# A decoder trunk whose pre-norm roots are applied as tiles leave PSUM, with blocks as the outer loop of the first four tiles and GpSimd adding squares

## The diff under test

- The dense block's pre-norm, and both pre-norms of the second layer (`kv`, `b`): the blocks of `h` are scaled by the gain alone and split as soon as each residual block is added. The reciprocal root multiplies the tiles as VectorE takes them out of PSUM (gate, up, ckv, cq, and the rotated key). SiLU then runs on ScalarE in SBUF, and VectorE multiplies gate and up afterwards.
- The first four tiles of each of these stages (two gate and two up tiles; two ckv and two cq tiles) run with the eight blocks as outer loop, and the sum of squares comes after them.
- For five norms (`ao`, `f`, `fo`, `b`, `bo`) GpSimd adds the squares of blocks 0 to 6 into one block, and TensorE multiplies ones with that block and with the last.
- The chunks `dkr` and the second `dq` become one chunk, `dqr`, with two loads; the order of ckv, cq and krope and the places where chunks are split ahead change.

```diff
-    plan += [("dkv", 0, KD * LORA), ("dkr", 0, KD * ROPE), ("dq", 0, KD * 256), ("dq", 1, KD * 128)]
+    plan += [("dkv", 0, KD * LORA), ("dq", 0, KD * 256), ("dqr", 0, KD * (P + ROPE))]
...
-        plan += [("f_g", 2 * j, "A"), ("f_g", 2 * j + 1, "A"), ("f_u", 2 * j, "V"), ("f_u", 2 * j + 1, "V")]
-    plan += [("f_down", m, "A") for m in range(KD)] + [("ckv", m, "A") for m in range(KL)] + [("krope", 0, "V")]
-    plan += [("cq", m, "A") for m in range(KQ)]
+        plan += [("f_g", 2 * j, "V"), ("f_g", 2 * j + 1, "V"), ("f_u", 2 * j, "V"), ("f_u", 2 * j + 1, "V")]
+    plan += [("f_down", m, "A") for m in range(KD)] + [("ckv", m, "V") for m in range(KL)]
+    plan += [("cq", m, "V") for m in range(KQ)] + [("krope", 0, "V")]
...
+ADDED = {name: (i + 1) * (KD - 2) for i, name in enumerate(("ao", "f", "fo", "b", "bo"))}
...
+            def sum_added(name, at=ALL):
+
+                pe.wait_ge(sq_added, ADDED[name])
+                nc.tensor.matmul(banks[6 + NORM[name] % 2][:, at], ones, sq[:, 0, at], start=True, stop=False)
+
             def sum_taken(name):
 
-                for k in range(KD):
-                    pe.wait_ge(sq_ready, SQ[name] + k + 1)
-                    sum_block(name, sq[:, k, :], k)
+                sum_added(name)
+                pe.wait_ge(sq_ready, SQ[name] + KD)
+                sum_block(name, sq[:, KD - 1, :], KD - 1)
...
-                if m:
-                    sum_emptied("ao", "a_out", m - 1, sq[:, m - 1, :])
+            sum_added("ao")
             sum_emptied("ao", "a_out", KD - 1, sq[:, KD - 1, :])
 
             pe.wait_ge(in_const, 16)
+            def blocks_outside(tiles):
+
+                ps = [bank_of(name, m) for name, m, _, _, _, _, _, _ in tiles]
+                for k in range(KD):
+                    for o, (name, m, wc, c0, act, at, ready, keys) in zip(ps, tiles):
+                        pe.wait_ge(act_lo, ready(k))
+                        last = product(o[:, at], [x[:, k, c0:c0 + P] for x in wc], [x[:, k, at] for x in act],
+                                       k == 0, k == KD - 1)
+                        if k == KD - 1:
+                            mark(last, ("tile", TN[(name, m)]), *keys)
+
+            wg, wu = chunk("f_gate", 0), chunk("f_up", 0)
+            blocks_outside([(name, m, wc, P * m, u, ALL, lambda k: PART["f"] + k + 1,
+                             [("chunk", CH[(key, 0)])] if m else [])
+                            for name, key, wc in (("f_g", "f_gate", wg), ("f_u", "f_up", wu)) for m in range(2)])
             sum_taken("f")
-            for j in range(KF // 2):
+            for j in range(1, KF // 2):
                 for name, key in (("f_g", "f_gate"), ("f_u", "f_up")):
                     wc = chunk(key, j)
                     for m in (2 * j, 2 * j + 1):
-                        columns_tile(name, m, wc, P * (m % 2), u, KD, P, *([("chunk", CH[(key, j)])] if m % 2 else []),
-                                     need="f" if (name, m) == ("f_g", 0) else None)
+                        columns_tile(name, m, wc, P * (m % 2), u, KD, P, *([("chunk", CH[(key, j)])] if m % 2 else []))
...
-                if q:
-                    for m in (2 * q - 2, 2 * q - 1):
-                        sum_emptied("fo", "f_down", m, sq[:, m, :])
-            for m in (KD - 2, KD - 1):
-                sum_emptied("fo", "f_down", m, sq[:, m, :])
-
+            sum_added("fo")
+            sum_emptied("fo", "f_down", KD - 1, sq[:, KD - 1, :])
+
+            ub = (ub_hi, ub_lo)
+            wk, wq = chunk("dkv", 0), chunk("dq", 0)
+            blocks_outside([("ckv", m, wk, P * m, u, ALL, lambda k: PART["kv"] + 2 * k + 1,
+                             [("chunk", CH[("dkv", 0)])] if m else []) for m in range(KL)] +
+                           [("cq", m, wq, P * m, ub, REAL, lambda k: PART["kv"] + 2 * k + 2,
+                             [("chunk", CH[("dq", 0)])] if m else []) for m in range(2)])
             sum_taken("b")
-            wc = chunk("dkv", 0)
-            for m in range(KL):
-                columns_tile("ckv", m, wc, P * m, u, KD, P, *([("chunk", CH[("dkv", 0)])] if m else []),
-                             need=None if m else "kv")
-            columns_tile("krope", 0, chunk("dkr", 0), 0, u, KD, QK, ("chunk", CH[("dkr", 0)]))
-            for m in range(KQ):
-                columns_tile("cq", m, chunk("dq", m // 2), P * (m % 2), (ub_hi, ub_lo), KD, P,
-                             *([("chunk", CH[("dq", m // 2)])] if m else []), need=None if m else "b", at=REAL)
-                if m == 0:
-                    for k in range(KL):
-                        sum_emptied("ckv", "ckv", k, sq[:, k, :])
+            (q_hi, r_hi), (q_lo, r_lo) = chunk("dqr", 0)
+            columns_tile("cq", 2, (q_hi, q_lo), 0, ub, KD, P, at=REAL)
+            columns_tile("krope", 0, (r_hi, r_lo), 0, u, KD, QK, ("chunk", CH[("dqr", 0)]))
+            for k in range(KL):
+                pe.wait_ge(latent_sq, k + 1)
+                sum_block("ckv", sq[:, k, :], k)
             for k in range(KQ):
-                sum_emptied("cq", "cq", k, sq[:, KL + k, REAL])
+                pe.wait_ge(latent_sq, KL + k + 1)
+                sum_block("cq", sq[:, KL + k, REAL], k)
...
-                if j:
-                    for m in (2 * j - 2, 2 * j - 1):
-                        sum_emptied("bo", "b_out", m, sq[:, m, REAL])
-            for m in (KD - 2, KD - 1):
-                sum_emptied("bo", "b_out", m, sq[:, m, REAL])
+            sum_added("bo", REAL)
+            sum_emptied("bo", "b_out", KD - 1, sq[:, KD - 1, REAL])
...
+            def add_squares(name, ready, at=ALL):
+
+                for m in range(1, KD - 1):
+                    pool.wait_ge(*ready(m))
+                    if m > 1:
+                        pool.wait_ge(sq_added, ADDED[name] - (KD - 1 - m))
+                    nc.gpsimd.tensor_tensor(sq[:, 0, at], sq[:, 0, at], sq[:, m, at], ALU.add).then_inc(sq_added, 1)
+
+            add_squares("ao", lambda m: (emptied["A"], EMPTIED[TN[("a_out", m)]]))
+            add_squares("f", lambda m: (sq_ready, SQ["f"] + m + 1))
+            add_squares("fo", lambda m: (emptied["A"], EMPTIED[TN[("f_down", m)]]))
+            add_squares("b", lambda m: (sq_ready, SQ["b"] + m + 1))
...
+            add_squares("bo", lambda m: (emptied["A"], EMPTIED[TN[("b_out", m)]]), REAL)
...
+            def split_blocks(parts, after, n):
+
+                for k in range(KD):
+                    act.wait_ge(after, n + k + 1)
+                    for hi, gain, at in parts:
+                        nc.scalar.activation(hi[:, k, at], hT[:, k, at], ACT.Copy, scale=pr(gain, k)).then_inc(act_hi, 1)
+                    nc.scalar.activation(sq[:, k, :], hT[:, k, :], ACT.Square).then_inc(sq_ready, 1)
...
-            squares(res_done, RES["ao"])
+            ahead(CH[("f_gate", 1)])
+            split_blocks([(u_hi, "f_pre", ALL)], res_done, RES["ao"])
             root("f")
-            rounded("f", u_hi, sq, KD)
+            ahead(CH[("f_up", 1)])
             prime(ACT.Silu)
 
             def f_round(m):
-                act.wait_ge(emptied["V"], EMPTIED[TN[("f_u", m)]])
+                act.wait_ge(f_h_done, m + 1)
                 nc.scalar.copy(hid_hi[:, m, :], f_h[:, m % 4, :]).then_inc(fhi_done, 1)
 
             for j in range(KF // 2):
                 ahead(CH[("f_gate", j)] + 2)
                 for m in (2 * j, 2 * j + 1):
-                    if m >= 2:
-                        act.wait_ge(emptied["V"], EMPTIED[TN[("f_u", m - 2)]])
-                    empty("f_g", m, f_silu[:, m % 2, :], ACT.Silu)
+                    act.wait_ge(emptied["V"], EMPTIED[TN[("f_g", m)]])
+                    nc.scalar.activation(f_silu[:, m % 2, :], f_silu[:, m % 2, :], ACT.Silu).then_inc(f_silu_done, 1)
...
-            squares(res_done, RES["fo"])
+            ahead(CH[("dqr", 0)])
+            split_blocks([(u_hi, "kv_norm", ALL), (ub_hi, "b_pre", REAL)], res_done, RES["fo"])
             root("b")
-            rounded("kv", u_hi, sq, KD)
-            rounded("b", ub_hi, mix, KD, REAL)
-            ahead(CH[("dkv", 0)] + 2)
-            for m in range(KL):
-                empty_squared("ckv", m, ckv[:, m, :], sq[:, m, :])
-            ahead(CH[("dkr", 0)] + 2)
-            for m in range(KQ):
-                ahead(CH[("dq", m // 2)] + 2)
-                empty_squared("cq", m, cq[:, m, REAL], sq[:, KL + m, REAL], REAL)
-                if m == 0:
-                    root("ckv")
+            ahead(CH[("ukv", 0)])
+            for n, (src, part) in enumerate([(ckv[:, k, :], ALL) for k in range(KL)] +
+                                          [(cq[:, k, REAL], REAL) for k in range(KQ)]):
+                act.wait_ge(emptied["V"], EMPTIED[TN[("ckv", 0)]] + n)
+                nc.scalar.activation(sq[:, n, part], src, ACT.Square).then_inc(latent_sq, 1)
+            root("ckv")
+            rounded("ckv", ckv_hi, ckv, KL)
+            act.wait_ge(krope_done, 1)
             root("cq")
```

(100 more changed lines are left out.)

## The program it belongs to

```python
def rms_norm(x, gain):
    return x * lax.rsqrt(jnp.mean(x * x, axis=-1, keepdims=True) + RMS_EPS) * gain

# layer 0: recurrent block, then the dense block
mix = rglru_block(rms_norm(h, a_pre_norm), ...)
h = h + rms_norm(mix, a_post_norm)
g, up = split(rms_norm(h, f_pre_norm) @ w_gate_up)      # 1024 -> 2 x 3072
h = h + rms_norm((silu(g) * up) @ w_down, f_post_norm)  # 3072 -> 1024

# layer 1: latent keys and values, attention, then 8 experts
ckv, k_rope = split(rms_norm(h, kv_norm) @ w_dkv, [256])      # 1024 -> 256 + 32
k_nope, v = split(rms_norm(ckv, latent_norm) @ w_ukv)
cq = rms_norm(rms_norm(h, b_pre_norm) @ w_dq, q_norm)         # 1024 -> 384
q = cq @ w_uq
h = h + rms_norm(attention(q, k_nope, rope(k_rope), v) @ w_o, b_post_norm)
h = h + rms_norm(moe_swiglu(rms_norm(h, m_pre_norm), ...), m_post_norm)
```

## The kernel as it stood

| what | value |
|---|---|
| time, median of 3 runs | 1633.96 us (1633.31 to 1634.13) |
| profiled execution, own time | 1633.86 us |
| its span in the profile | 1631.3 us |
| TensorE (PE) busy | 1524.7 us, 93% of the span |
| VectorE (DVE) busy | 1207.1 us, 74% |
| ScalarE (ACT) busy | 1045.7 us, 64% |
| GpSimd (POOL) busy | 30.8 us, 2% |
| chain that ended last | PE 83%, DVE 8%, ACT 5%, issue 3% |
| mean granted clock of TensorE | 0.968 |

### Its profile

The page is one execution under the profiler, slowest core; times in us unless marked ns, Lnnn a source line. Parts: engine busy times, 40 slices in busy tenths (PEclk is TensorE's granted clock), DMA queues, the critical chain, the costliest instruction groups (busy, mean ns, idle before and its releaser), DMA issues.

```text
span 1631.3 us, 22094 instructions
## 1 busy us (share of the span) xinstructions
PE 1524.7 (93%) x8110; PEld 1299.9 (80%) x8110; DVE 1207.1 (74%) x1203; ACT 1045.7 (64%) x1109; POOL 30.8 (2%) x48
## 2 busy tenths in 40 slices
PE   7787999997788859999999999999999999999996
PEld 6787999997676857887887887887887887887884
DVE  6675545436645358978988988988888988888896
ACT  6874444443655246776767776777767777777775
POOL 2000000000200110000000000000000000000000
PEclk9998999998899869999999999999999999999998
DMA  8345455541312229999999999999999999999993
GB/s 262 120 129 165 155 181 169 170 143 56 107 52 78 65 79 340 361 330 355 358 331 358 356 345 342 351 350 347 341 358 343 348 355 340 344 360 341 343 364 126
DMA packets 222352, 424.87 MB, mean 260 GB/s; under 512 B 7760, under 2 KB 76624, under 8 KB 222304
## 3 DMA queue, kind: packets, MB, share of 16 engines
q1 hardware_dynamic: 222128, 423.68, 74.8%
q0 software_dynamic: 176, 0.53, 0.1%
HBM read 423.13 MB, written 1.05 MB: 260 GB/s over the span
## 4 chain that ended last, share of the span: by engine, by line
PE 83%; DVE 8%; ACT 5%; issue 3%; DMA 0%; ACTq 0%; DVEq 0%; SPq 0%
PE bank L401 25%; PE bank L402 24%; PE bank L403 24%; DVE w_lo L1563 2%; PE bank L670 2%; ACT w_hi L1189 2%; PE bank L705 1%; PE bank L422 1%; DVE w_lo L1303 1%; PE bank L651 1%; DVE x_lo L1651 1%; ACT w_hi L939 1%; DVE mix_sq L1317 1%; DVE rstd L1312 1%; PE bank L442 1%
## 5 line engine op out<-in xcount | busy, mean ns | idle before, releaser
L1563 DVE TENSOR_TENSOR w_lo<-raw,w_hi 128x2048 fp32r<-128x2048 f32 x338 | 768.2, 2288 | 143.3 <-ACT w_hi L1189 139.9
L1189 ACT CAST w_hi<-raw 128x2048 fp32r<-128x2048 f32 x338 | 645.4, 1916 | 268.6 <-PE bank L403 268.6
L401 PE MATMUL bank<-w_hi,x_hi 128*128 128x512 f32 x896 | 367.6, 410 | 5.6 <-DVE x_lo L1651 4.8
L403 PE MATMUL bank<-w_hi,x_lo 128*128 128x512 f32 x896 | 350.6, 391 | 0.0
L402 PE MATMUL bank<-w_lo,x_hi 128*128 128x512 f32 x896 | 350.5, 391 | 0.0
L1303 DVE TENSOR_TENSOR w_lo<-raw,w_hi 128x2048 fp32r<-128x2048 f32 (+8 forms) x93 | 153.0, 1668 | 168.2 <-ACT w_hi L939 168.1
L401 PEld LDWEIGHTS bank<-w_hi,x_hi 128*128 128x128 f32 x896 | 168.8, 188 | 50.7 <-issue 12.7
L401 PE MATMUL bank<-u_hi,w_hi 128*128 128x272 f32 (+2 forms) x632 | 188.0, 298 | 19.0 <-DVE u_lo L1331 8.7
L402 PEld LDWEIGHTS bank<-w_lo,x_hi 128*128 128x128 f32 x896 | 168.9, 188 | 40.5 <-issue 7.7
L403 PEld LDWEIGHTS bank<-w_hi,x_lo 128*128 128x128 f32 x896 | 168.6, 188 | 36.4
L402 PE MATMUL bank<-u_lo,w_hi 128*128 128x272 f32 (+2 forms) x632 | 185.8, 294 | 0.0
(11 more groups left out here) (274 smaller groups left out, 1642.2 us busy)
## 6 DMA issues: line engine op xcount, KB each, us to landing
raw<-in_m_w_gate_up SPq DMA_DIRECT2D x226, 1024.0 KB, 7.1
raw<-in_m_w_down SPq DMA_DIRECT2D x112, 1024.0 KB, 7.2
raw<-in_f_w_gate_up SPq DMA_DIRECT2D x24, 1024.0 KB, 5.1
raw<-in_f_w_down SPq DMA_DIRECT2D x12, 1024.0 KB, 5.1
raw<-in_a_w_in SPq DMA_DIRECT2D x10, 1024.0 KB, 7.4
raw<-in_a_w_out SPq DMA_DIRECT2D x8, 640.0 KB, 4.3
raw<-in_b_w_o SPq DMA_DIRECT2D x4, 1024.0 KB, 5.2
raw<-in_b_w_uq SPq DMA_DIRECT2D x4, 576.0 KB, 4.1
```

The source lines that it names most:

```text
L401: nc.tensor.matmul(o, a[0], b[0], start=start, stop=False)
L403: return nc.tensor.matmul(o, a[1], b[0], start=False, stop=stop)
L1189: nc.scalar.copy(w_hi[(NC0 + c) % SPLIT][:], raw[slot][:]).then_inc(hi_done, 1)
L1563: nc.vector.tensor_tensor(w_lo[s][:], raw[(NC0 + c) % RAW][:], w_hi[s][:].bitcast(F32), ALU.subtract)\
```

## Timing with the edit

Change in run time: -1.6%.

| | before | after |
|---|---|---|
| time, median of 4 runs | 1634.05 us (1633.31 to 1635.37) | 1607.76 us (1606.97 to 1609.25) |
| ratio, 95% interval | | 0.984 [0.9827, 0.9853] |
| profiled execution, its span | 1633.86 us, 1631.3 us | 1608.1 us, 1606.3 us |

What follows compares the result with a forecast made beforehand. TensorE was taken as the limit where tiles are computed, a serial chain of VectorE, ScalarE and sum products between them. Gains of 7, 10 and 10 us sum to 27 us, giving 1606.5 us, range 1599 to 1615.

Steps and rivals of the forecast that it cites:

- The sums, 7 us: Three post norms: six of eight square blocks per norm go to GpSimd; about fifteen 0.46 us blocks leave the path, 7 us.
- The dense block, 10 us: Dense block's entry: second reciprocal, eight sum blocks and separate normalisation leave the path; four tiles share each block; 10 us gained.
- the time of the four tiles and two sum blocks: Dense block's entry: starting about 151, with a low clock at first, they end at 164.5 against an estimated 174.5 before.
- the low clock that the forecast named: Start of the dense block's four tiles: a low clock was allowed for in the end put at 164.5.
- The second layer, 12 us less 2 for a later wait: Second layer's entry: 51.6 us to the first ukv product become near 39.5; less perhaps 2 us of wait, 10 us gained.
- The stretch from the last f_down tile to the first ukv product: Second layer's entry, from 382.55 to 434.17 before: 51.6 us would become near 39.5, added up from single terms.
- the `w_lo` operations (lows) of a ukv chunk: Second layer, before the first ukv product: the ukv lows would take 6.3 us, their price before.
- The latent norm: Second layer, before the first ukv product: it would take 6 us.
- the eight residual blocks: Second layer's entry, after about 5 us to the first residual: eight blocks of 1.7 us.
- The later wait: Second layer: the second ukv chunk comes later relative to its use, costing perhaps 2 us of wait.
- The rival, a VectorE that stalls TensorE: Gate and up tiles: VectorE's scaling makes TensorE wait 3 us in each of eleven passes, about 1640 us; slower 0.03.

## Looking back

### Why the prediction came close, and where its terms were off

The forecast was 1606.5 us, and 1607.76 was measured. Its sum was 7 us for sums that leave TensorE, 10 for the entry of the dense block and 10 for the second layer.

**The main cause.** What makes the kernel faster is the new order at the two entries: the pre-norm's root is applied as tiles leave PSUM, and the first four tiles follow the residual block by block. With this order and every sum still on TensorE, the kernel took 1616.82 us, 17.4 less than before (1634.26). GpSimd's additions then bring the other 9.1 us, but only on top of it: on the kernel before they brought nothing (1635.11 against 1633.78 us). With the dense block's entry put back the changed kernel took 1622.42 us, with the second layer's 1620.36. The order of the query and key tiles and of their chunks belongs to the second entry and was not run apart from it. About 3.8 us of that entry's gain need no root at the tiles, as an estimate from one run: with a single wait that keeps GpSimd's key copies away from the `w_lo` operations of a ukv chunk, the kernel before took 1630.43 us.

**The sums, 7 us: right where they were counted, incomplete as a step.** At the three post norms the chain gained 2.73, 2.1 and 2.1 us; at the first it was 1.5 to 2.3 in four other traces with the same additions. What the step left out is that the same additions serve the two pre-norms, where in the old order they stand on the path: from root to root that stretch grew from 10.18 to 14.25 us and from 10.46 to 14.20. The 7.8 us ate the gain of the sums. In the new order the four tiles cover the additions, and the gain stays. The prediction didn't make this distinction; its term holds because the other parts are there, which is luck.

**The dense block, 10 us: 8.0.** The start was placed rightly, at about 151 with the root at 146.11: the first gate product came 5.0 us after the post norm's root. (The row read as the first gate product of before, at 161.26, is that of the second block; the first stood at 160.59. The sum doesn't use it: it goes by the end of the four tiles, estimated at 174.5, which was 174.7.) The term that was mis-sized is the time of the four tiles and two sum blocks, put at 13.5 us; it was 15.9. At the later pace, 96 products of nearly 0.13 us and two blocks of 0.46 are already 13.2, so next to nothing was left for the low clock that the forecast named. In the changed kernel's windows TensorE was busy for 6.00 of 6.00 us from 150 to 156 with a granted clock of 0.64, and again from 156 to 162 with 1.00, so it was TensorE at 1.2 GHz, 0.23 us for a product instead of 0.13, and not VectorE that set the pace (window, us, busy of PE, weight load, DVE, ACT, POOL, then clock):

```profile
150.00:156.00 6.00, 6.00 (x35) 6.00 (x34) 6.00 (x12) 2.62 (x7) 3.16 (x4) 0.64 0.00 0
156.00:162.00 6.00, 6.00 (x50) 6.00 (x49) 4.72 (x5) 1.61 (x4) 1.49 (x2) 1.00 0.03 6
```

Some 26 products, from 148.4 to 154.4 us, took 0.10 us more than the later ones, 2.6 us in all; ahead of them TensorE had been idle for 5 us.

**The second layer, 12 us less 2 for a later wait: 17.2 less 6.0.** The net, 11.2, lies near the 10 of the forecast by luck, since errors cancel. The stretch from the last f_down tile to the first ukv product was put at 39.5 us, of 51.6 before; the terms named for it add up to 37.9 only, and it took 34.1. The largest miss are the `w_lo` operations (lows) of a ukv chunk, priced at 6.3 us by the row of before; they took 2.40. That row held GpSimd's copies of the rotated key, which ran beside it; with the copies held back, the kernel before took 2.50 us for the same operations and 1630.43 us in all. The latent norm took 5.0 us in place of 6. Against it, the eight residual blocks took 14.6 us from the first on in place of 13.6, since additions of GpSimd held up six VectorE operations by 0.5 us each; with the sums of this norm on TensorE the same blocks took 11.4. The later wait was forecast at 2 us and was 6.0: the second ukv chunk is now split after the normalisation of cq, ScalarE casts eight pieces (3.83 us) before it empties the first key tiles, and TensorE waits 3.0 us for the bank. The key copies now run beside that normalisation, whose three operations took 2.93 us instead of 1.28, so part of the price of the copies stands here again. The waits of TensorE from 404 to 432 us in the changed kernel (who, for whom, us, times, longest):

```profile
PE bank L416 <- DVE ckv_lo L1382: 3.2, 1, 3.2
PE bank L416 <- ACT kT L1184: 3.0, 1, 3.0
```

The first of them lies ahead of the ukv products. The remaining 3 us go with a lower clock, 0.82 over that stretch against 0.92 before; whether an earlier split of the second chunk would give both back wasn't tried.

**The rival, a VectorE that stalls TensorE: did not happen.** It does 15.92 us in 25 of the gate and up stretch, 3 more than before, and TensorE is busy for all 25. From the end of the first four tiles (after the change, of the sums behind them) to the post norm's root the changed kernel took 207.3 us and the kernel before 209.7, of which 2.2 are sums that left f_down, so the scaling cost TensorE nothing there.

### What to carry to other kernels

A norm's scale that commutes with the product can be applied when the product leaves PSUM; then the products start with the first residual block, and the pass that normalises ahead of them is gone. In the dense block, where more tiles follow, root and reciprocal hide behind products as well; in the second layer, where the next step needs the tiles, they stayed on the chain (0.50 and 1.86 us from 392.88). Work that was moved to GpSimd paid here only where its chain was covered, and it held up VectorE beside it: the same additions were worth nothing ahead of that change and 9.1 us after it. And a duration read from a row is good for the neighbours that the row had: before it goes into a sum, look at what GpSimd did in the same microseconds.

### What the chip showed that was not expected

- While GpSimd adds two tensors in SBUF, a VectorE operation with two SBUF operands that starts meanwhile takes 0.91 to 0.94 us on the chain instead of 0.35 to 0.42; without the additions none of them did. Beside GpSimd's key copies, four operations took 6.29 us instead of 2.50. The Trainium skill's page "SBUF — State Buffer", section "Who interferes with whom", states that a VectorE instruction with two SBUF inputs contends with a GpSimd instruction that reads SBUF. The traces agree: at 378.83 us VectorE began first, kept its 0.49 us, and GpSimd's addition grew from 0.89 to 1.01.
- Sums that seem to cost TensorE 5.9 us between two stages also kept its clock up. With GpSimd's additions alone put into the kernel before, TensorE was idle from 144.2 to 156.2 us and was granted 0.50 from 150 to 168; with the sums at work in that gap it was granted 0.93 from 156 to 162 and 0.78 from 162 to 168. From the pre-norm's root to the post norm's root behind the dense block, the sums that left f_down make 2.2 us less; that stretch got 1.2 us shorter.
